# Forty elementwise products of the DeltaNet solve moved from GpSimd to VectorE

**Profiler page.** One profiled execution on the slowest core, in us unless ns is written; L12 is line 12 of the kernel. 1 busy time (PEld: TensorE's weight loads), 2 busy tenths in 40 slices (PEclk: granted clock), 3 DMA queues, 4 the chain that ended last, 5 costly groups with the idle time before them and its releaser, 6 DMA issues.

```text
span 2015.0 us, 27115 instructions
## 1 busy us (share of the span) xinstructions
PE 1925.9 (96%) x10976; PEld 1644.5 (82%) x10976; DVE 1498.0 (74%) x1827; ACT 1126.1 (56%) x1249; POOL 117.8 (6%) x107
## 2 busy tenths in 40 slices
PE   9987989899999998988999999999999999999998
PEld 8976858899998986767978888888888888888886
DVE  8658675555548657665588888988889888898986
ACT  5543423343335543423477777777777777777775
POOL 1003222000000003222000000000000000000000
PEclk9987989999999986988999999999999999999999
DMA  7400000544434300002489999999999999999994
GB/s 303 163 27 1 1 1 19 202 166 169 158 136 172 132 27 1 1 1 85 178 319 351 354 353 357 351 342 352 350 361 350 343 355 347 361 352 366 356 361 181
DMA packets 64195, 443.56 MB, mean 220 GB/s; under 512 B 8172, under 2 KB 8204, under 8 KB 13632
## 3 DMA queue, kind: packets, MB, share of 16 engines
q1 hardware_dynamic: 62032, 437.87, 58.3%
q0 software_dynamic: 1760, 3.78, 0.5%
q10 hardware_dynamic: 272, 0.10, 0.0%
HBM read 440.66 MB, written 2.17 MB: 220 GB/s over the span
## 4 chain that ended last, share of the span: by engine, by line
PE 87%; DVE 10%; issue 1%; ACT 0%; DMA 0%; POOL 0%; SPq 0%; DVEq 0%; POOLq 0%; ACTq 0%
PE ps L1908 23%; PE ps L1910 22%; PE ps L1909 22%; PE ps L2280 2%; PE ps L2295 2%; PE ps L1921 2%; PE ps L2299 2%; DVE cacc L1271 2%; DVE w_lo L1179 2%; PE ps L2452 1%; PE ps L2074 1%; PE ps L2463 1%; PE ps L2121 1%; PE ps L2252 1%; PE ps L2157 1%
## 5 line engine op out<-in xcount | busy, mean ns | idle before, releaser
L1236 DVE TENSOR_TENSOR m_lo<-raw,m_hi 128x2048 fp32r<-128x2048 f32 x336 | 768.3, 2289 | 135.9 <-ACT m_hi L835 135.7
L835 ACT ACTIVATE m_hi<-raw 128x2048 fp32r<-128x2048 f32 x336 | 644.2, 1918 | 269.1 <-PE ps L1910 269.1
L1908 PE MATMUL ps<-m_hi,xe_hi 128*128 128x512 f32 x896 | 358.5, 400 | 0.0
L1909 PE MATMUL ps<-m_hi,xe_lo 128*128 128x512 f32 x896 | 353.6, 395 | 0.0
L1910 PE MATMUL ps<-m_lo,xe_hi 128*128 128x512 f32 x896 | 353.6, 395 | 0.0
L1179 DVE TENSOR_TENSOR w_lo<-raw,w_hi 128x1024 fp32r<-128x1024 f32 (+1 forms) x164 | 183.6, 1155 | 122.8 <-ACT w_hi L800 122.8
L1908 PE MATMUL ps<-u_hi,w_hi 128*128 128x272 f32 x800 | 236.7, 296 | 14.4 <-DVE u_lo L1229 10.0
L1910 PE MATMUL ps<-u_lo,w_hi 128*128 128x272 f32 x800 | 232.9, 291 | 0.0
L1909 PE MATMUL ps<-u_hi,w_lo 128*128 128x272 f32 x800 | 231.7, 290 | 0.0
L800 ACT ACTIVATE w_hi<-raw 128x1024 fp32r<-128x1024 f32 (+1 forms) x164 | 159.7, 1002 | 127.2 <-PE ps L1910 121.9
L1910 PEld LDWEIGHTS ps<-m_lo,xe_hi 128*128 128x128 f32 x896 | 168.0, 187 | 41.2
(11 more groups left out here) (398 smaller groups left out, 2824.3 us busy)
## 6 DMA issues: line engine op xcount, KB each, us to landing
raw<-in_moe_units SPq DMA_DIRECT2D x336, 1024.0 KB, 4.9
raw<-in_dense_units SPq DMA_DIRECT2D x57, 1024.0 KB, 4.8
raw<-in_dense_units SPq DMA_DIRECT2D x16, 768.0 KB, 5.0
raw<-in_dense_units SPq DMA_DIRECT2D x8, 896.0 KB, 4.5
w_uq<-in_mla_w_uq SPq DMA_DIRECT2D x2, 768.0 KB, 4.4
mats<-in_c_mats POOLq DMA_DIRECT2D x1, 1216.0 KB, 11.0
h<-in_h_rows SPq DMA_DIRECT2D x2, 544.0 KB, 4.6
bias_rows<-bias_row POOLq DMA_DIRECT2D x1, 1088.0 KB, 25.9
```

The costliest lines, as they stand in the source:

```text
L835: nc.scalar.activation(m_hi[k % RING][:, :], raw[:, slot, :], ACT.Copy).then_inc(m_hi_ready, 1)
L1236: V.tensor_tensor(m_lo[k % RING][:, :], raw[:, mslot(k), :], m_hi[k % RING][:, :].bitcast(F32), ALU.subtract).then_inc(m_lo_ready, 1)
L1908: mm(o, w[0], x[0], start=first, stop=False)
L1909: mm(o, w[1], x[0], start=False, stop=False)
```

**Starting point.**

| what | value |
|---|---|
| median of 3 runs | 2009.34 us (2009.08 to 2016.89) |
| the profiled execution's own time | 2016.89 us |
| its span in the profile | 2015.0 us |
| PE busy | 1925.9 us (96%) |
| DVE busy | 1498.0 us (74%) |
| ACT busy | 1126.1 us (56%) |
| POOL busy | 117.8 us (6%), 107 instructions |
| chain that ended last | PE 87%, DVE 10%, issue 1%, POOL 0% |

**Computes.**

```python
k_beta = k * beta[..., None]
v_beta = v * beta[..., None]
a_mat = jnp.where(strict, jnp.einsum("nbhid,nbhjd->nbhij", k_beta, k) * decay, 0.0)
lhs = a_mat + jnp.eye(DN_CHUNK, dtype=jnp.float32)
value = lax.linalg.triangular_solve(lhs, v_beta, left_side=True, lower=True, unit_diagonal=True)
k_cumdecay = lax.linalg.triangular_solve(lhs, k_beta * jnp.exp(gc)[..., None], ...)
qk = jnp.einsum("nbhid,nbhjd->nbhij", q, k) * decay

def step(state, xs):
    q_i, k_i, value_i, kcd_i, qk_i, gc_i = xs
    v_new = value_i - kcd_i @ state
    out = (q_i * jnp.exp(gc_i)[..., None]) @ state + qk_i @ v_new
    g_last = gc_i[..., -1]
    k_w = k_i * jnp.exp(g_last[..., None] - gc_i)[..., None]
    state = state * jnp.exp(g_last)[..., None, None] + jnp.einsum("bhcd,bhce->bhde", k_w, v_new)
    return state, out
```

**Modification.** The five kinds of side products leave POOL, where only the masks remain, and become DVE instructions. DVE issues two of the ten after the T update of each of levels 0 to 4, in the order Vb, PT (triangle), QE, PT (decay), KW for direction 0 and then the same for direction 1. Ahead of them it waits for its own T update of that level. The waits on POOL's `vb` and `kw` go.

```diff
 def dn_pool_order():
-    out = []
-    for s in range(2):
-        for n in range(1, LEVELS):
-            out += [("mask", s, n, d) for d in range(2)]
-            if n <= len(SIDES):
-                out += [(SIDES[n - 1], s, d) for d in range(2)]
-    return out
+    return [("mask", s, n, d) for s in range(2) for n in range(1, LEVELS) for d in range(2)]
...
-                        for d in range(2):
-                            if n > len(SIDES):
-                                break
-                            kind, t, c = SIDES[n - 1], (s, 1 - s)[d], 16 * d
...
-                            if kind == "vb":
-                                out_, in0, in1 = x["Vb"], v_tok[:, t, :, :], bc(gcol[:, t, 1, 4 * d:4 * d + 4], 2, P)
...
-                            dn_pool.mark(nc.gpsimd.tensor_tensor(out_, in0, in1, ALU.mult), kind, s, d)
...
+                    later = []
+                    for d in range(2):
+                        c, t = 16 * d, tiles[d]
+                        later += [(B[d]["Vb"], v_tok[:, t, :, :], bc(bd[d], 2, P)),
+                                  (B[d]["PT"], qk[:, t, :, :], bc(mat(M_TRI + d), 1, H)),
+                                  (B[d]["QE"], qkv[:, 0:4, tok[d]], B[d]["QE"]),
+                                  (B[d]["PT"], B[d]["PT"], B[d]["DT"]),
+                                  (B[d]["KW"], k_tok[:, t, :, :], bc(cols[:, c + 4:c + 8], 2, P))]
                     for n in range(LEVELS):
                         turn_of_others()
...
                             S.mark(i, "T", s, n, d)
                         if s == 0 and n < 5:
                             meta_level(n)
+                        if later:
+                            own("T", s, n, 1)
+                        for _ in range(min(2, len(later))):
+                            V.tensor_tensor(*later.pop(0), ALU.mult)
                     turn_of_others()
                     for d in range(2):
                         c = 16 * d
                         pe_w("ks", s, d)
-                        dn_pool.wait(dve, l, "vb", s, d)
...
                     for d in range(2):
                         act_w("vnew", s, d)
-                        dn_pool.wait(pe, l, "kw", s, d)
```

More of the change, by code:

```diff
@@ L72 @@
 LOGITS, TURNED = (4, 5), (6, 7)
-SIDES = ("vb", "pt_tri", "qe", "pt", "kw")
 FIRST_GATHERS = (3, 5, 1, 3)
@@ L760, in _ @@
                                          "mask", s, n, d)
-                        for d in range(2):
-                            if n > len(SIDES):
-                                break
-                            kind, t, c = SIDES[n - 1], (s, 1 - s)[d], 16 * d
-                            x = {k: v[:, :, :] for k, v in batch[d].items()}
-                            tok = slice(META + P * t, META + P * t + P)
-                            if kind == "vb":
-                                out_, in0, in1 = x["Vb"], v_tok[:, t, :, :], bc(gcol[:, t, 1, 4 * d:4 * d + 4], 2, P)
[L769 to L778, removed]
-                            dn_pool.mark(nc.gpsimd.tensor_tensor(out_, in0, in1, ALU.mult), kind, s, d)
         @block.scalar
```

**Predicted.** The prediction took PE as the limit over the whole span (96% busy). About -1.5 us returned on the chain and +1 us exposed came to about nothing beside 2009.34 us: 2008.8 us expected, between 2002 and 2014 us.

**Outcome.** The kernel now needs 0.61% more time.

With the forty products on DVE the kernel takes 2023.6 us (median of 4 runs, 2021.92 to 2025.72), beside 2012.91 us for the kernel before in the same comparison. The ratio is 1.0061, 95% interval 1.0041 to 1.0081: slower by about 12 us. The record holds ten executions of the new kernel (2021.56 to 2028.07 us, mean 2025.2) and four of the kernel before (mean 2013.0); these means give the 1.0061, while the two medians above lie 10.7 us apart.

What follows compares the result with a forecast made beforehand.

Steps and rivals of the forecast that it cites:

- The size of the new work: Both DeltaNet stretches: 40 added DVE products at 0.683 us each, 27.3 us in all.
- DVE has slack at most levels: DeltaNet stretches: PE ends last at most levels, leaving DVE about 1.4 us of slack per update.
- the exchange at the early levels: Layer 0's first step, some four levels with DVE full: returns 4 x 0.7, about 3 us, half on the chain.
- the stall from one turn: While two POOL products run, DVE's L1414 takes 1.43 us instead of 0.36; two cost a busy DVE about 2.1 us.
- 0 to 0.2 us for a level: About 16 other levels: DVE work exposed at each, up to 3 us in all and typically 1.
- the right way for a slower outcome: PE waits for attention turns behind the products: all 27.3 us exposed, 2036.7 us; chance of slower by over 0.5% 0.07.
- the solve's own product: Layer 0, 160 to 312 us: a level's first PE product waits only 1.0 us for DVE.

**Why the prediction was wrong.**

The main cause of the measured slowdown is one pair of the twenty pairs of new DVE products. It stands ahead of the attention turn (the attention work that each engine does between two pieces of the solve) that follows level 2 of the first DeltaNet step of layer 0. It makes that turn 1.2 us late, the turn's instructions then meet POOL's masks and stretch by another 2 us, PE idles 2.4 us, and the next 12 us of full PE work run at a granted clock of 0.50 (1.2 GHz) instead of 1.00 (2.4 GHz). Level 3 took 17.6 us instead of 10.1. With no pair at this place, and the rest of the list one level later, the ratio to the kernel before fell from 1.0061 to 1.0021; with one such pair alone added to the kernel before, the ratio was 1.0055.

- **The forecast was no change, 2008.8 us with a range of 2002 to 2014; measured were 2023.6 us, ratio 1.0061.** The kernel before was at 2012.91 us in that comparison, so part of the distance to the forecast is the baseline; but the forecast's own baseline of 2009.34 us times 1.0061 is 2021.6 us, outside as well.
- **The size of the new work, 40 x 0.683 us, was right.** The median product took 0.686 us; nine of the forty met a mask on POOL and took 1.04 to 1.77 us.
- **That DVE has slack at most levels, so that most of the work is hidden, was right.** From level 5 of layer 0's first step to the last level of its second, the trace of the kernel after falls back by 0.1 us more (7.4 to 7.5 us). With all pairs behind the turn, in DVE's wait for PE, the forty products cost nothing that could be measured (ratio 0.9987, 0.9963 to 1.0011).
- **The step that failed first: the exchange at the early levels was to return 0.7 us each, since two products on POOL stall DVE for 2.1 us and two on DVE cost 1.37.** It took the stall from one turn, at level 2, and applied it to all, half of it on the chain. In the traces level 2 did get 0.89 us shorter, but level 1 got 1.11 us longer, and level 3 7.57 us. At level 3 of the kernel before, the first attention turn was not stalled: its three instructions for the probabilities took 0.36, 0.15 and 0.50 us, and were through or started before POOL's masks began at 201.36 us. The second turn was, beside POOL's side products (1.22 and 1.48 us instead of 0.15 and 0.50), but PE did not wait for it. So there was nothing on the chain to give back. The new pair pushed the first turn under the masks, which had not moved, and made a stall that hadn't existed.
- **The step that failed second: a delay was priced as DVE time, at 0 to 0.2 us for a level.** It named the right way for a slower outcome, that PE waits for the attention turn in program order, but priced it as 27.3 us spread evenly over twenty pairs. In truth most came from one pair, and it cost many times its own length: 1.2 us of DVE time, 2.4 us of PE idle time, then about 6 us because 12 us passed at half the clock (12 - 12 x 0.5). The sum of the last two, 8.4 us, is what levels 1 to 4 lost together (8.65 us). The sum had no term for the clock. The page of the profile before had a hint of it: the granted clock was down to 0.7 and 0.6 in two slices of the DeltaNet stretches (the fourth and the sixteenth digit of PEclk). And the trace of before showed the same case two levels earlier, in level 1. The prediction took from the table of PE's waits only that of the solve's own product, 1.0 us; the waits for the attention's DVE work stand in the same table:

```profile
PE ps L2086 <- DVE pr L1416: 1.6, 1, 1.6
...
PE ps L2105 <- DVE cols L1431: 1.2, 1, 1.2
```

Behind them, from 176 us on, PE ran at 0.50, and its 16 products of level 2 took 3.78 us, where the next 16 took 2.02:

```profile
188.00:192.00 4.00, 4.00 (x20) 3.56 (x17) 1.79 (x4) 1.45 (x5) 1.27 (x1) 0.50 0.00 0
192.00:242.00 50.00, 49.01 (x372) 41.81 (x371) 31.87 (x80) 19.66 (x60) 15.90 (x13) 1.00 0.00 1
```

The Trainium skill, "TensorE: Matmul & The Clock Gate", section "Part 1: The HAM clock gate", gives this gate two states, 1.2 and 2.4 GHz. In "HAM oscillation" it says that waits between pieces of work can send TensorE back to the lower one. By that rule a late turn is to be priced with the slow work behind it; the traces agree, with 0.99 in the 3 us of idling, 0.50 for the 12 us behind, and 1.00 over the same work where PE didn't wait.

For the stretched instructions, the traces show that DVE's `L1389`, on 88x1 elements and with both inputs in SBUF, takes 0.15 us alone and 1.23 us with a POOL mask running. In the kernel before, 8 of its 20 instances met an instruction on POOL and took 0.99 to 1.22 us, and the other 12 took 0.15 us. The Trainium skill, "SBUF — State Buffer", section "SBUF: two separate sides", states that VectorE with two SBUF inputs and a GpSimd instruction that reads SBUF share a port pair as an exclusive lock, so that one blocks for the other's whole instruction. The trace agrees: an addition of 1.08 us to an instruction of 0.15 is a wait for one mask (1.25 us) that was already running, not a slower rate. The attention's score instruction, one of whose inputs is in PSUM, took 0.43 to 0.44 us beside POOL's work in the kernel before and 0.42 to 0.44 us without it.

Open: 0.2% that the kernel without the pair of level 2 stays behind the kernel before has no place in the traces, which are single executions of kernels whose executions lie 7 us (that kernel) and 11 us (before) apart. Of the 9.3 us between the two spans, about 1.9 us come behind level 4. One step of 1.5 us in them is again the clock: in the feed-forward PE waits 2.1 us in the traces of both kernels, but only in that of the kernel after the granted clock is 0.57 in the 4 us behind, and 1.00 before. So idling of this length does not bring the fall each time, and what decides it stays open. That the stretch by POOL's masks was needed for the drop of the clock, besides the 1.2 us of the pair itself, was read from the timeline and not tried alone. Nor is it shown why one of nine executions of the kernel with one pair added took about as long as the kernel before.

**What to carry to other kernels.**

Where several mixers share the engines in program order, put filler work between the end of the shared turn and the wait for the next result, not in front of the turn: the same forty products gave a ratio to the kernel before of 1.0061 in front of the turn and 0.9987 behind it, there with executions 19 us apart. Price a new delay at the place where it falls, by the timeline of that very level and with what runs on the neighbouring engine, and ask whether PE will idle: 2.4 us of idling brought 12 us of work at 1.2 GHz, so that 1.2 us of DVE work cost about 8 us in this place, and 11 us where one pair was added to the kernel before. An average slack, or a stall read from another level, doesn't say that.

**What the runs showed of the hardware.**

A single late turn was enough. PE waited 1.18 us, ran 0.43 us, waited 1.21 us more, and the clock fell, as PE took work again at 205 us, from 0.99 to 0.50 and stayed there for 12 us in which PE was always busy. In the kernel with one pair added, 3.7 us of waits again brought a stretch of 12 us at 0.50, and the following 14 us were still at 0.86. Small differences in the order of early levels so decide over about 8 us each, in both directions: in the traced execution of the kernel with the pairs behind the turns, level 1 took 7.84 us less than in that of the kernel before, without one matmul less. The clock does not fall after every wait, nor in every execution. A wait of 2.1 us in layer 0's feed-forward stands in all five traces; in those of the kernel after and of the kernel with the pairs behind the turns the next 4 us ran at a mean granted clock of 0.57 and 1.4 to 1.5 us were lost; in the other three the clock stayed at 1.00. With one pair added, eight of nine executions took 2025.18 us or more at a mean granted clock of 0.959 to 0.962, and one took 2015.13 us at 0.969. The 26 executions of the kernel before lie between 2006.75 us, at 0.971, and 2017.73 us, at 0.964.
